# The mixer's input products woven into its scan, with the keys of the 8-token blocks on GpSimd

## The chip, the cores and the metric

The kernel runs as one program on 1 core of a Trainium2 chip. The metric is device time in microseconds (us) of one execution, as the median of several runs. Lower is better.

## The reference, cut to what matters

The reference is an encoder trunk of two layers over 256 tokens of width 1024, all in fp32. Each layer has a mixer, a feed-forward part (dense in layer 0, top 2 of 8 experts in layer 1) and a gated embedding. The change is in the mixer alone:

```python
u = rmsnorm(h, norm_mix[i])
proj = (u @ w_in[i]).astype(f32)          # gq gk gv gr glr hq hf_f hf_b hv hr
# two head groups, GLA (4 heads, key 64) and HGRN2 (4 heads, key 128), two directions each
def step(state, inp):                      # chunks of 64 tokens
    b = jnp.cumsum(g_c, axis=-2)
    o_inter = einsum('bhck,bhkv->bhcv', q_c * exp(b), state)
    decay = exp(where(mask, b_t - b_s, 0.0)) * mask
    scores = einsum('bhtsk,bhsk->bhts', q_c[..., None, :] * decay, k_c)
    o = o_inter + einsum('bhts,bhsv->bhtv', scores, v_c)
    ...
o_gla, o_hg = bidir_gla(...), bidir_gla(...)
y = o * rsqrt(mean(o * o) + 1e-5) * w * silu(gate)     # per head, gates gr and hr
h = h + concat(y_gla, y_hg) @ w_out[i]
```

## The kernel before, in words

Weights come as units of 1 MB (128 partitions x 2048 fp32). SP loads a unit into one of six slots of `ring` (`load`, L420 to L425), ScalarE copies its high part into `W` (`high`, L963), VectorE subtracts that to get the low part (`low`, L1385), and TensorE multiplies in three passes, high x high, high x low, low x high (`three`, L538). `W` has three places, so unit n+3 may be copied only once TensorE has used unit n; `follow` (L968) is that wait and the copy. A product of one unit is 48 matmuls.

The mixer is written out by hand in each engine's own order; an engine works through its list strictly in turn and waits on semaphores.

- `PROJ` (L43) is the order of the 19 input products (17 units, and two small decay products from the low-rank gate). In it the output gates gr and hr come first, then the HGRN2 queries and forget gates, then the GLA part and the values. `project` (L603) does all of them on TensorE, and `PROJ_BANK` places them in turn in the eight PSUM banks. On ScalarE and VectorE the loop over `PROJ` in `mixer` (L1025, L1493) takes each result out of PSUM, activates it and splits the next unit.
- `scan` (L634) follows once all values are there. The scan has six units of 128 key channels: units 0 and 1 hold two GLA heads each, units 2 to 5 one HGRN2 head each. For a unit VectorE forms differences of cumulated log decays for blocks of 8, 16 and 32 tokens (`difference`, L1462), ScalarE exponentiates them (L1070 to L1088), and GpSimd multiplies them by keys and queries (L1336 to L1367). For the blocks of 8 tokens VectorE does this itself (`diagonal`, L1485): it multiplies the queries' side and the keys' side each by the guard factor `SUB_SCALE` and by Q or K. The products lie in `X` and `X2`; `X` shares its memory with `W`, `X2` with `XH` and `XL`, so the scan begins only after the products.
- TensorE multiplies the products in 32 groups of scores (`scores`, L640), VectorE masks each group (`mask`, L1577) and adds its halves up (`add_up`, L1590), and TensorE multiplies the masked scores by the values (`weighted`, L648). `TAKEN` (L89) says after which group of scores a group is weighted. Groups 0 to 7 belong to unit 0, 8 to 15 to unit 1, then four groups to each unit.
- When the last group is weighted, ScalarE squares the head outputs, VectorE gates them (`gated`, L1568), and `mix_out` (L688) turns them and multiplies them by `w_out`. The first output units are copied and split at that point (L1095 to L1104, L1621 to L1625), not before.

The loads run ahead by six units; since nothing is split during the scan, the load queue stands still there.

## Time and profile before

| | |
|---|---|
| time, median of 3 runs | 1730.16 us (1726.85 to 1731.67) |
| the profiled execution: its time, its span | 1726.62 us, 1724.8 us |
| TensorE busy | 1666.7 us, 97% |
| VectorE, ScalarE, GpSimd busy | 1355.3, 1101.0, 124.9 us |
| mean granted TensorE clock | 0.972 |

The span is the time from the first to the last instruction of the execution that the profiler recorded. The page shows busy times of each engine; a TensorE record counts from its start to its modelled end, so neighbouring records overlap, and the distance between two starts is the pace. Layer 0's mixer products run from 16.6 us, its scan from 124 us; layer 1's products begin at about 460 us and its scan at 566 us. The profile's rows carry line numbers of the kernel before.

### The profile page before, as it was taken

The numbers are of one execution on the slowest core, as the hardware profiler recorded it, in microseconds if no ns is written. First come the engines' busy times: TensorE is split into PE (matmuls) and PEld (weight loads), VectorE is DVE, ScalarE is ACT, GpSimd is POOL, SyncE is SP. The second block draws the span as 40 slices with busy tenths as digits, with TensorE's granted clock in tenths as the row PEclk, the third lists the DMA queues.
The fourth block names the chain that finished last, engine by engine and source line by source line (L and its number), as shares of the span: only waits on it lengthen the run. The fifth ranks groups of instructions, "written<-read, shape, count | busy, mean of one in ns | idle before, by whom it ended". The sixth has DMA issues, their size and how long they took to land.

```text
span 1724.8 us, 25028 instructions
## 1 busy us (share of the span) xinstructions
PE 1666.7 (97%) x9492; PEld 1455.0 (84%) x9497; DVE 1355.3 (79%) x1288; ACT 1101.0 (64%) x1193; POOL 124.9 (7%) x160
## 2 busy tenths in 40 slices
PE   7999899999999889999999999999999999999996
PEld 7988799999999778878888888888888888888876
DVE  5586855555648877898898998998998988988975
ACT  6453554344745555777777777777777777777755
POOL 0026400000000940000000000000000000000000
PEclk9995999999999789999999999999999999999998
DMA  9530055565564004899999999999999999999970
GB/s 321 178 123 1 25 195 184 182 195 171 152 185 153 1 1 147 318 359 354 374 360 346 374 357 342 370 356 352 364 365 348 358 342 374 356 343 381 352 272 25
DMA packets 180917, 446.46 MB, mean 259 GB/s; under 512 B 8044, under 2 KB 82424, under 8 KB 180856
## 3 DMA queue, kind: packets, MB, share of 16 engines
q1 hardware_dynamic: 180856, 445.61, 72.6%
q8 instruction: 42, 0.69, 0.2%
q14 instruction: 19, 0.16, 0.0%
HBM read 444.54 MB, written 1.05 MB: 258 GB/s over the span
## 4 chain that ended last, share of the span: by engine, by line
PE 83%; DVE 10%; ACT 4%; issue 2%; DMA 0%; SPq 0%; DVEq 0%; ACTq 0%
PE bank L540 25%; PE bank L542 25%; PE bank L541 24%; DVE W L1389 3%; PE bank L645 2%; PE bank L658 2%; ACT W L966 2%; PE bank L783 2%; PE bank L793 1%; DVE X L1473 1%; DVE X L1587 1%; PE bank L597 1%; DVE X L1595 0%; PE bank L559 0%; PE bank L812 0%
## 5 line engine op out<-in xcount | busy, mean ns | idle before, releaser
L1389 DVE TENSOR_TENSOR W<-ring,W 128x2048 fp32r<-128x2048 f32 x421 | 963.0, 2289 | 242.6 <-ACT W L966 240.5
L966 ACT ACTIVATE W<-ring 128x2048 fp32r<-128x2048 f32 x421 | 806.5, 1918 | 335.6 <-PE bank L542 334.5
L540 PE MATMUL bank<-W,VH 128*128 128x512 f32 x896 | 351.8, 393 | 1.2 <-DVE W L1389 1.2
L542 PE MATMUL bank<-W,VL 128*128 128x512 f32 x896 | 349.2, 390 | 0.0
L541 PE MATMUL bank<-W,VH 128*128 128x512 f32 x896 | 348.8, 389 | 0.0
L540 PE MATMUL bank<-W,HH 128*128 128x512 f32 x536 | 210.4, 392 | 1.1 <-DVE HL L1799 1.1
L542 PE MATMUL bank<-W,HL 128*128 128x512 f32 x536 | 208.8, 390 | 0.0
L541 PE MATMUL bank<-W,HH 128*128 128x512 f32 x536 | 208.7, 389 | 0.0
L540 PEld LDWEIGHTS bank<-W,VH 128*128 128x128 f32 x896 | 168.2, 188 | 36.4 <-issue 2.0
L542 PEld LDWEIGHTS bank<-W,VL 128*128 128x128 f32 x896 | 168.2, 188 | 35.4
L541 PEld LDWEIGHTS bank<-W,VH 128*128 128x128 f32 x896 | 168.3, 188 | 33.9
L540 PE MATMUL bank<-W,XH 128*128 128x256 f32 x448 | 128.6, 287 | 4.4 <-DVE XL L1419 2.9
L542 PE MATMUL bank<-W,XL 128*128 128x256 f32 x448 | 127.5, 285 | 0.0
L541 PE MATMUL bank<-W,XH 128*128 128x256 f32 x448 | 127.5, 285 | 0.0
L540 PEld LDWEIGHTS bank<-W,HH 128*128 128x128 f32 x536 | 100.7, 188 | 21.9 <-DVE W L1389 1.9
L542 PEld LDWEIGHTS bank<-W,HL 128*128 128x128 f32 x536 | 100.6, 188 | 21.5
L541 PEld LDWEIGHTS bank<-W,HH 128*128 128x128 f32 x536 | 100.7, 188 | 20.1
L540 PE MATMUL bank<-UH,W 128*128 128x256 f32 x352 | 99.7, 283 | 0.0
L542 PE MATMUL bank<-UH,W 128*128 128x256 f32 x352 | 99.6, 283 | 0.0
L541 PE MATMUL bank<-UL,W 128*128 128x256 f32 x352 | 99.6, 283 | 0.0
L540 PEld LDWEIGHTS bank<-W,XH 128*128 128x128 f32 x448 | 86.6, 193 | 7.1 <-DVE W L1389 5.6
L542 PEld LDWEIGHTS bank<-W,XL 128*128 128x128 f32 x448 | 86.7, 193 | 0.0
(263 smaller groups left out, 2306.8 us busy)
## 6 DMA issues: line engine op xcount, KB each, us to landing
ring<-in_w_exp_gate_dram SPq DMA_DIRECT2D x112, 1024.0 KB, 5.7
ring<-in_w_exp_up_dram SPq DMA_DIRECT2D x112, 1024.0 KB, 5.3
ring<-in_w_exp_down_dram SPq DMA_DIRECT2D x112, 1024.0 KB, 5.5
ring<-in_w_in_dram SPq DMA_DIRECT2D x34, 1024.0 KB, 6.0
ring<-in_w_dense_gate_dram SPq DMA_DIRECT2D x11, 1024.0 KB, 5.3
ring<-in_w_dense_up_dram SPq DMA_DIRECT2D x11, 1024.0 KB, 5.4
ring<-in_w_dense_down_dram SPq DMA_DIRECT2D x11, 1024.0 KB, 5.2
ring<-in_w_out_dram SPq DMA_DIRECT2D x8, 1024.0 KB, 5.4
```

Of the source, the lines that this page charges most:

```text
L540: mm(out, left[0], right[0], start=start, stop=False, skip_group_check=True)
L541: mm(out, left[0], right[1], start=False, stop=False, skip_group_check=True)
L542: return mm(out, left[1], right[0], start=False, stop=stop, skip_group_check=True)
L597: mm(psum[bank][:, :], ZB[:, 0:P], ZB[:, :], start=True, stop=True, skip_group_check=True)
L645: last = mm(psum[4 + n % 4][:, c * P:(c + 1) * P], k_ap, q_ap, start=True, stop=True)
L658: last = mm(o, masked_scores(L, n)[:, c * P:(c + 1) * P], V[:, s, head * P:(head + 1) * P], start=(part == 0 and c == 0), stop=(part == 1 ...
L783: last = mm(psum[2 + k // 4][:, (k % 4) * P:(k % 4 + 1) * P], part[:, t, k * P:(k + 1) * P], PICK[:, t, :], start=(t == 0 and part is NH), ...
L793: last = nc.tensor.transpose(psum[2 + m // 4][:, (m % 4) * P:(m % 4 + 1) * P], HS[:, m // 4, (m % 4) * P:(m % 4 + 1) * P], ident)
L966: fn(W[:, n % SPLIT_RING, 0, :], ring[:, n % RING, :], ACT.Copy).then_inc(high_ready, 1)
L1389: tt(W[:, s, 1, :], ring[:, n % RING, :], W[:, s, 0, :].bitcast(F32), ALU.subtract).then_inc(split_ready, 1)
L1473: last = tt(both_ways(xb, (2 + part) * 2 * T + role * T, m, 0), both_ways(G, first + u * T, m, step), part_of(G, first + u * T + m - 1 + role,
L1587: tt(masked_scores(L, n)[:, 0:w], psum[4 + n % 4][:, 0:w], CST[:, O_MASK + PART_OF[g] * 512:][:, 0:w], ALU.mult).then_inc(masked, 1)
```

## The change: what it does

The order of the products is turned round: low-rank gate, GLA query, key, decays and value first, then the HGRN2 parts, and the output gates last. `project` and `scan` become one list, `project_and_scan`, in which groups of scores and weighted groups stand between the products. VectorE's and ScalarE's lists are written out anew to match. The decay products move from `X` and `X2` into slots 3 to 5 of `ring` (`decays`), so the input units use slots 0 to 2 alone; masked scores go into `hn`, the squares into `XH`, the gated outputs into `SR`. The output gates are copied out of PSUM and go through Silu at the end. Three output units are copied and split between the last groups. The fourth waits for the last scores before its load. The keys' side of the 8-token blocks is multiplied on GpSimd, and its guard factor goes into the exponential as a bias. The warm-up products ahead of the scan are gone. Shortened to its core:

```diff
+LN_SUB_SCALE = -9.704060527839234
-PROJ = [("gr", 0, "tok", "a"), ("gr", 1, "tok", "a"), ("hr", 0, "tok", "a"), ("hr", 1, "tok", "a"),
...
+PROJ = [("glr", 0, "low", "v"), ("gq", 0, "col", "v"), ("gk", 0, "col", "v"), ("z", 0, "decay", "v"), ("z", 1, "decay", "v"),
+        ("gv", 0, "tok", "v"), ("gv", 1, "tok", "a"), ("hq", 0, "col", "s"), ("hq", 1, "col", "s"), ("hff", 0, "col", "s"),
+        ("hff", 1, "col", "s"), ("hfb", 0, "col", "s"), ("hfb", 1, "col", "s"), ("hv", 0, "tok", "a"), ("hv", 1, "tok", "v"),
+        ("gr", 0, "tok", "a"), ("gr", 1, "tok", "a"), ("hr", 0, "tok", "a"), ("hr", 1, "tok", "a")]
+PROJ_BANK = {s[:2]: b for s, b in zip(PROJ, (4, 5, 6, 7, 0, 5, 6, 3, 4, 2, 3, 4, 2, 3, 4, 3, 4, 3, 4))}
...
+SLOT_CYCLE = (2, 0, 1, 3, 4, 5)
...
+        def decays(u, a):
+            half = 2 * u + a // 4
+            return ring[:, 3 + half % 3, (a % 4) * 2 * T:(a % 4 + 1) * 2 * T].rearrange("p (d t) -> p d t", d=2)
+        softplus = ring[:, 5, 0:4 * T]
+        def masked_scores(n):
+            return hn[:, :, :].rearrange("p t d -> p (t d)")[:, (n % 4) * 512:(n % 4 + 1) * 512]
...
             for n, u in enumerate(UNITS):
+                if u[0] == "out" and u[2] == 3:
+                    sp.wait_ge(score_full, (u[1] + 1) * NGROUP)
                 load(n, source(u))
...
+                # TensorE, project_and_scan
+                part_of_proj("glr", 0)
+                part_of_proj("gq", 0)
...
+                part_of_proj("hq", 1)
+                scores(0, 1, 2)
+                part_of_proj("hff", 0)
+                weighted(0, 1, 2)
+                scores(3, 4, 5)
+                part_of_proj("hff", 1)
+                weighted(3, 4, 5)
+                scores(6, 7, 8)
+                part_of_proj("hfb", 0)
+                weighted(6, 7, 8)
+                scores(9, 10, 11)
+                part_of_proj("hfb", 1)
+                weighted(9, 10, 11)
+                scores(12, 13, 14)
+                part_of_proj("hv", 0)
+                weighted(12, 13, 14)
+                scores(15)
+                part_of_proj("hv", 1)
+                weighted(15)
+                part_of_proj("gr", 0)
+                scores(16, 17)
+                part_of_proj("gr", 1)
+                weighted(16, 17)
+                scores(18, 19)
+                part_of_proj("hr", 0)
+                weighted(18, 19)
+                scores(20, 21)
+                part_of_proj("hr", 1)
+                weighted(20, 21)
+                scores(22, 23)
+                for g in range(24, NGROUP, 2):
+                    weighted(g - 2)
+                    scores(g)
+                    weighted(g - 1)
+                    scores(g + 1)
...
+                # ScalarE: unit(x) is follow(x), copy of the unit three after x
+                def near(u):
+                    n = L * 6 + u
+                    act.wait_ge(diff_ready, 4 * n + 1)
+                    level(u, 0)
+                    act.wait_ge(diff_ready, 4 * n + 2)
+                    fn(decays(u, 1), decays(u, 0), ACT.Exp, scale=-1.0, bias=LOG_SCALE[:, 0:1]).then_inc(exp_ready, 1)
+                    fn(decays(u, 0), decays(u, 0), ACT.Exp).then_inc(exp_ready, 1)
+                    act.wait_ge(diff_ready, 4 * n + 3)
+                    level(u, 1)
...
+                near(0)
+                unit("hq", 0)
+                far(0)
+                near(1)
+                unit("hq", 1)
+                unit("hff", 0)
+                far(1)
+                query(0)
+                query(1)
+                unit("hff", 1)
...
+                fn(G[:, :, 2:6, :], G[:, :, 2:6, :], ACT.Ln).then_inc(logf_ready, 1)
+                take_tokens("hv", 0)
+                unit("hv", 0)
+                edges(1)
+                near(2)
+                far(2)
+                unit("hv", 1)
+                near(3)
+                take_tokens("gr", 0)
+                unit("gr", 0)
+                edges(2)
+                far(3)
+                take_tokens("gr", 1)
+                unit("gr", 1)
+                near(4)
+                take_tokens("hr", 0)
+                unit("hr", 0)
+                far(4)
+                take_tokens("hr", 1)
+                unit("hr", 1)
+                near(5)
+                head_squares(L, 0, 0)
+                head_squares(L, 1, 1)
+                far(5)
+                for t in range(NT):
+                    last = fn(SR[:, t, :], SR[:, t, :], ACT.Silu)
+                last.then_inc(gates_ready, 1)
...
+                # GpSimd, ahead of the 16-token level
+                        if i == 1:
+                            pool.wait_ge(exp_ready, 10 * n + 3)
+                            x1 = decays(u, 1)
+                            nc.gpsimd.tensor_tensor(x1, x1, K[:, :, u, :], ALU.mult).then_inc(own_keys_ready, 1)
...
                 def diagonal(u):
+                    x0 = decays(u, 0)
+                    stt(x0, x0, SUB_SCALE, part_of(Q, u * T, [[0, 2], [1, T]]), ALU.mult, ALU.mult).then_inc(diag_ready, 1)
-                    stt(xb[:, 1, :, :], xb[:, 1, :, :], SUB_SCALE, K[:, :, u, :],
-                        ALU.mult, ALU.mult).then_inc(diag_ready, 1)
...
+                # VectorE: blocks(g) masks and adds up, low(base + n) splits input unit n
+                totals(0)
+                difference(0, 0)
+                low(base + 6)
+                difference(0, 1)
+                low(base + 7)
+                diagonal(0)
+                difference(0, 2)
+                scaled("hq", 0)
+                difference(1, 0)
+                difference(1, 1)
+                low(base + 8)
+                diagonal(1)
+                scaled("hq", 1)
+                blocks(0, 1, 2)
+                low(base + 9)
...
+                blocks(12, 13, 14)
+                bounded(1)
+                low(base + 14)
+                dve.wait_ge(logf_ready, L + 1)
+                link(chunk_sums(range(2, 4)))
+                totals(1)
+                difference(2, 0)
+                difference(2, 1)
+                blocks(15)
+                diagonal(2)
+                difference(2, 2)
+                value("hv", 1)
+                low(base + 15)
+                difference(3, 0)
+                difference(3, 1)
+                low(base + 16)
+                blocks(16, 17)
+                diagonal(3)
+                link(chunk_sums(range(4, 6)))
+                totals(2)
+                difference(3, 2)
+                low(base + 17)
+                blocks(18, 19)
+                difference(4, 0)
+                difference(4, 1)
+                low(base + 18)
+                blocks(20, 21)
+                diagonal(4)
+                difference(4, 2)
+                low(base + 19)
+                blocks(22, 23)
+                difference(5, 0)
+                difference(5, 1)
+                blocks(24, 25)
+                diagonal(5)
+                difference(5, 2)
...
-                low(last_unit + 1)
                 for b in range(4):
                     scaled_low(("yT", L), b, 4 + b, lambda k: (C_GON if k < 4 else C_HON) + L)
-                low(last_unit + 2)
-                low(last_unit + 3)
```

## Rows read from the trace of the kernel before

**Rows 1.** Page: busy time of each engine, and the chain that ended last.
```profile
PE 1666.7 (97%) x9492; PEld 1455.0 (84%) x9497; DVE 1355.3 (79%) x1288; ACT 1101.0 (64%) x1193; POOL 124.9 (7%) x160
...
PE 83%; DVE 10%; ACT 4%; issue 2%; DMA 0%; SPq 0%; DVEq 0%; ACTq 0%
```

**Rows 2.** Windows, layer 0: stretch, length, busy by engine, granted clock, DMA share, GB/s.
```profile
16.60:28.60 12.00, 11.99 (x100) 11.99 (x101) 7.85 (x17) 10.32 (x18) 0.00 (x0) 1.00 1.10 351
28.60:116.00 87.40, 85.46 (x703) 84.46 (x702) 58.04 (x72) 49.03 (x48) 0.00 (x0) 1.00 0.66 204
...
124.00:148.00 24.00, 19.28 (x103) 17.36 (x103) 19.09 (x29) 11.69 (x37) 22.09 (x29) 0.64 0.00 1
...
172.00:200.00 28.00, 21.67 (x168) 20.45 (x167) 24.45 (x40) 15.79 (x61) 21.19 (x26) 0.94 0.01 1
```

**Rows 3.** Windows of 2 us in layer 1's scan, columns as above.
```profile
590.00:592.00 2.00, 0.00 (x1) 0.00 (x0) 2.00 (x5) 1.53 (x4) 1.86 (x3) 0.87 0.00 0
592.00:594.00 2.00, 1.92 (x7) 1.70 (x8) 2.00 (x5) 1.06 (x3) 2.00 (x4) 0.50 0.00 0
```

**Rows 4.** Groups on VectorE: line, tiles, shape, count, busy us, mean ns, idle before.
```profile
L1389 DVE TENSOR_TENSOR W<-ring,W 128x2048 fp32r<-128x2048 f32 x421 | 963.0, 2289 | 242.6 <-ACT W L966 240.5
L1473 DVE TENSOR_TENSOR X<-G 128x256 f32<-128x256 f32 x72 | 50.8, 746 | 0.1
L1587 DVE TENSOR_TENSOR X<-bank,CST 128x512 f32<-128x512 f32 (+1 forms) x64 | 39.3, 616 | 36.9 <-PE bank L645 32.4 <-PE bank L658 2.8 <-issue 1.6
...
L1595 DVE TENSOR_TENSOR X<-X 128x256 f32<-128x256 f32 x32 | 14.6, 458 | 0.0
L1480 DVE TENSOR_TENSOR X<-G 128x512 f32<-128x512 f32 x12 | 12.5, 1043 | 0.0
...
L1490 DVE SCALAR_TENSOR_TENSOR X<-X,K 128x512 f32<-128x512 f32 x12 | 11.3, 940 | 0.0
```

**Rows 5.** Timeline of VectorE, both layers: start us, length us, line, count, idle before.
```profile
32.02 2.29 DVE L1389 TENSOR_TENSOR W<-ring,W 128x2048 fp32r<-128x2048 f32 x1 [2.46 <-ACT W L966]
...
116.42 0.76 DVE L1473 TENSOR_TENSOR X<-G 128x256 f32<-128x256 f32 x2
...
131.32 1.81 DVE L1473 TENSOR_TENSOR X<-G 128x256 f32<-128x256 f32 x2
...
206.92 2.28 DVE L1389 TENSOR_TENSOR W<-ring,W 128x2048 fp32r<-128x2048 f32 x1
...
465.52 2.29 DVE L1389 TENSOR_TENSOR W<-ring,W 128x2048 fp32r<-128x2048 f32 x1 [1.12 <-ACT W L966]
```

**Rows 6.** Groups on ScalarE, columns as for VectorE.
```profile
L966 ACT ACTIVATE W<-ring 128x2048 fp32r<-128x2048 f32 x421 | 806.5, 1918 | 335.6 <-PE bank L542 334.5 <-DMA ring<-in_w_in_dram 1.1
...
L1076 ACT ACTIVATE X<-X 128x256 f32<-128x256 f32 x72 | 26.0, 409 | 74.2 <-DVE X L1473 74.1
L1087 ACT ACTIVATE X<-G,TOT 128x64 f32<-128x64 f32 x96 | 24.0, 332 | 0.0
```

**Rows 7.** Timeline of ScalarE, layer 0.
```profile
110.56 1.06 ACT L1065 ACTIVATE hn<-hn 128x1024 f32<-128x1024 f32 x1
...
200.47 3.70 ACT L966 ACTIVATE W<-ring 128x2048 fp32r<-128x2048 f32 x2
```

**Rows 8.** Groups on GpSimd.
```profile
L1342 POOL TENSOR_TENSOR X<-X,K 128x256 f32<-128x256 f32 x48 | 44.2, 921 | 509.2 <-ACT X L1076 509.2
...
L1342 POOL TENSOR_TENSOR X<-X,Q 128x512 f32<-128x512 f32 x12 | 16.1, 1340 | 0.0
```

**Rows 9.** Timeline of TensorE: scan at full clock, first output product of each layer.
```profile
197.78 0.83 PE L658 MATMUL bank<-V,X 128*128 128x128 f32 x6
198.45 1.06 PE L645 MATMUL bank<-X 128*128 128x128 f32 x8
...
210.13 0.36 PE L540 MATMUL bank<-W,XH 128*128 128x256 f32 x1 [0.47 <-DVE XL L1419]
...
650.04 0.35 PE L540 MATMUL bank<-W,XH 128*128 128x256 f32 x1 [0.48 <-DVE XL L1419]
```

More of the change, by code:

```diff
@@ new lines, in edges, with level @@
+                def edges(pair):
+                    us = slice(2 * pair, 2 * pair + 2)
+                    act.wait_ge(sums_ready, 3 * L + pair + 1)
+                    for d, place, c in ((0, 0, 1), (0, 3, 2), (1, 1, 2), (1, 2, 1)):
+                        fn(EF[:, d, us, place], TOT[:, d, us, c], ACT.Exp).then_inc(edge_ready, 1)
+                def level(u, i):
+                    for role in range(2):
+                        v = decays(u, 2 + i)[:, role, :]
+                        fn(v, v, ACT.Exp, scale=1.0 if role else -1.0).then_inc(exp_ready, 1)
@@ new lines, in mixer @@
+                unit("gq", 0)
+                if L == 0:
+                    for layer in range(DEPTH):
+                        fn(PH[:, layer, :, :],
+                           take(("pT", layer), 1 + layer)[:, :].rearrange("p (a n) -> p a n", a=2),
+                           ACT.Copy).then_inc(xh_ready, 1)
+                unit("gk", 0)
+                soft = softplus.rearrange("p (d u t) -> p d u t", d=2, u=2)
+                data(act, ("z", 1, L))
+                if L:
+                    act.wait_ge(split_ready, U0[("in", L, "glr", 0)])
@@ new lines, in value, with scaled @@
+                def value(part, piece):
+                    bank, _ = of_bank(part, piece)
+                    c = (0 if part == "gv" else 512) + piece * FG
+                    for t in range(NT):
+                        last = ts(V[:, t, c:c + FG], bank[:, t * FG:(t + 1) * FG], STAT[:, 2, 3 * L, t:t + 1], None, ALU.mult)
+                    last.then_inc(emptied["v"], 1)
+                def scaled(part, piece):
+                    _, two = of_bank(part, piece)
+                    us = slice(2 + 2 * piece, 4 + 2 * piece)
+                    to = Q[:, us, :] if part == "hq" else G[:, 0 if part == "hff" else 1, us, :]
+                    tt(to, two, roots, ALU.mult).then_inc(emptied["s"], 1)
```

549 lines of the change are left out of this document (264 added, 285 removed).

## The prediction

> **What bounds the kernel now.** Read first the page's busy times with its chain of waits: TensorE is busy 97% of the span and carries 83% of the chain; VectorE carries 10%, ScalarE 4% [rows 1]. That is a mean. The change touches only the mixer of each layer, so the stretches come next [rows 2]. While the 17 input products run (layer 0: 16.6 to 116), TensorE is full (85.5 of 87.4 us), ScalarE is busy 49 us, VectorE 58, GpSimd not at all. In the scan (124 to 200) it turns round: GpSimd 22 of 24 us, VectorE 19 of 24, DMA nothing, and TensorE does short products in gaps, for a time at half clock (granted 0.64 in the first stretch, 0.94 in the last). One stage leaves idle what the other needs. What a perfect overlap would be worth is the difference between TensorE's work and the time taken: 16.5 products of 48 records at 0.1216 us (85.46/703, [rows 2]), 5.8 us each, make 96 us; 384 scan records at 0.112 us (six in the 0.67 us between two starts, [rows 9]) make 43 us; with the small products some 141 us, against 193.5 us from 16.6 to the first output product at 210.13 [rows 2, 9]. So up to some 43 us a layer is there. The question is how much the new orders on VectorE and ScalarE, which both work strictly in turn, let through.
>
> **The change, step by step.** I follow one layer by the order of each queue until the first output product, which begins at 210.13 in layer 0 and 650.04 in layer 1 [rows 9]. Prices: a high copy on ScalarE 1.9 us, a low split on VectorE 2.3 (2.2 back to back) [rows 4, 6]; the two exponentials of a level 0.7, near (two levels and the two 128x512 of the own blocks) 2.4, far (a level, two 128x256 of the chunk and eight 128x64 pieces) 3.2 [rows 6]; a difference pair 0.76 with GpSimd still [rows 5].
>
> *Beside GpSimd.* The same pair took 1.81 us beside GpSimd [rows 5], about 0.5 more for each instruction; the 128x512 difference averages 1.04, the 128x512 multiplies 0.94 [rows 4]. No row shows a split of 128x2048 beside GpSimd, because the splits lay in the other stage. Either the surcharge is per instruction (a split 2.3 + 0.6 = 2.9) or in proportion (2.3 x 1.81/0.76 = 5.5). Below that, no gain is possible: nothing shortens a split. I take 2.9, because the long multiplies rose by about as much as the short differences. The Trainium skill (SBUF — State Buffer, Who interferes with whom) says that a VectorE instruction with two SBUF inputs and a GpSimd instruction that reads SBUF lock each other out for a whole instruction, and do not share; by it a split waits for one GpSimd instruction (0.9 us by [rows 8]) and then runs at full speed. That is the per-instruction reading, and the rows' 0.5 agrees; by the proportional one the sum would end some 36 us later.
>
> *To the softplus.* The decay products move to the front. Layer 0: the split of unit 3 ended at 34.3 [rows 5] behind a Silu table (1.28) and an eviction (0.72) that are no longer ahead of it, so 32.3; then root spread, decay input, query, split 4, two embedding splits, keys and decays in VectorE's order (0.5+0.4+0.7+2.2+1.3+1.3+1.7) to 40.2, and the three softplus functions with two table loads, 5.6 (the last ends 1.06 after 110.56, [rows 7]): 45.8. Layer 1: split 2 ends at 467.8 [rows 5], split 3 at 470.1; key product, keys and decays to 477.4; softplus 483.0.
>
> *From there (0) to the third group's masks.* VectorE alone sets the pace: sums and totals 4.8 (111.62 to 116.42, [rows 5, 7]), first differences 1.3, split 2.2, difference 0.8, split 2.9, one multiply 0.9 (the key multiply that stood beside it, 0.94 [rows 4], six a layer, is gone), differences 1.2 + 2.2 + 1.3, two query evictions 1.2, split 2.9, multiply 0.9, three masks with their sums (0.6 and 0.46 [rows 4]) 3.0: 25.5. The constant as a bias costs ScalarE no instruction.
>
> *TensorE's stretch.* Scores wait for masks, and so does TensorE, some 3 us here; then three products and 96 scan records: 3 x 5.8 + 96 x 0.112 = 28.2, to 53.7. VectorE's and ScalarE's work for it ends before it is asked for.
>
> *To the split of unit 14.* Eviction 0.7, bounding 3.1 (nine instructions, as before), split 2.3, masks 1.5, bounding 3.1, Ln 1.9, a value eviction 0.8, copy 1.9, split 2.3: 17.6, to 71.3. Here VectorE's order puts the group-15 masks behind chunk sums, so TensorE waits some 5 us.
>
> *Splits 15 to 19, the step that decides.* ScalarE now stands between VectorE's instructions: a far or near, an eviction, the copy, and only then may VectorE split and go on to masks and the next differences. Unit 2: sums 2.7, differences 1.3 + 1.2, masks and multiply 1.5, difference 1.2, far 3.2, copy 1.9, split 2.9: 15.9. Unit 3: difference 0.8, near 2.7, eviction 0.8, copy 1.9, split 2.6, masks 1.9, multiply 0.6, sums 2.7, difference 0.8, far 3.2, eviction 0.8, copy 1.9, split 2.9: 23.6. Unit 4 the same with one pair of masks (1.0) more and no sums: 21.9. Together 61.4, to 132.7. TensorE's share of a turn is two products and 48 records, 17 us, so TensorE waits 5 us in each. GpSimd's turn, with the added key multiply at 1.34 and thirteen others of 0.4 to 1.34 [rows 8], is some 12 us of 22: hidden; uncovered it would cost its 1.34 in each of six units.
>
> *The end.* Last unit: masks 1.0, differences 0.8, near 2.4, two sets of squares 2.1, masks and multiply in between, difference, far 3.2 (10.7), GpSimd's last six multiplies 3.7, scores, masks, weighted products 3.1 (17.5); the late Silu of the output gates (table 1.28, two of 1.0) runs beside GpSimd, costs nothing as long as it does, else 3.4. Root, normalising, first split 5.6: 23.1. Gone from here are the two copies of 3.70 at 200.47 and the split at 206.92 [rows 5, 7], now done during the scan. That is 155.8; I add 2.0 for some 25 hand-overs at 0.08 (a copy's 1.92 against its pace of 1.81): 157.8.
>
> *Costed at nothing.* Three ring slots instead of six: a load is issued when split n-3 is done and lands some 6 us later, at least 9 us ahead of its copy. The fourth output unit waits in SP's queue for all scores, with the next layer part's loads behind it: needed 17 us after the first output product. Other places for squares, softplus and gates; copies in place of four Silus; the warm-up products gone (6.4 us, in cover).
>
> **The sum.** Layer 0: 45.8 + 157.8 = 203.6 against 210.1, 6.5 us less. Layer 1: 483.0 + 157.8 = 640.8 against 650.0, 9.2 less. What follows is unchanged. The profiled execution took 1726.62 us (span 1724.8), 3.5 below the median 1730.16; 1726.6 - 15.7 = 1710.9, plus 3.5: **1714**.
>
> **Rivals.**
> *The overlap is full.* If ScalarE runs ahead so that the hand-overs hide, TensorE's 141 us bound: some 43 us a layer, 1644. For it: the idle of [rows 2]; against it: the queues' order. Half of it gives 1680.
> *Splits slow down beside GpSimd, slower than before.* Place: the seven splits 7, 8 and 15 to 19 on the chain. Price: 5.5 instead of 2.9, 18 us a layer: 1750. It turns the sign when those seven average above 2.9 + 7.9/7 = 4.0 us.
> *The clock.* In [rows 3] TensorE idled 2 us and then ran at 0.50. If each of five waits a layer is followed by a whole product at half clock (5.8 more), the first counts in full, the others beyond 5 us of slack: some 15 a layer, 1744. Against it: 0.94 in the last stretch with 128-row scores and many gaps [rows 2].
> *Nothing gained.* Hand-overs of 0.4 instead of 0.08 eat the 8 us a layer, or GpSimd, with one more multiply, ends last: 1730.
>
> **How the numbers follow.** No change is within 0.3%, 5.2 us, 1725 to 1735. Forecast 0.52 (its own range 1702 to 1726: 0.46 faster, 0.06 same); full or half overlap 0.15, all faster; slow splits 0.15 (0.12 slower, 0.03 same); clock 0.08 (0.06, 0.02); nothing 0.10 (0.07 same, 0.03 slower). Faster 0.61, same 0.18, slower 0.21. The range takes in half overlap's upper part and the lower part of the two slow cases: 1688 to 1742.
>
> **What would show it.** First output products near 203.6 and 640.8 after the start; splits of the second half near 2.9 us with VectorE idle before them, released by ScalarE's copy; TensorE idle some 5 us before weighted products, released by masks; clock near 1. A mean of 4 us in those splits, or a granted clock near 0.5 in the products after waits, would show the forecast wrong to the slow side; TensorE without idle in the products between, to the fast side.

## The result, and the profile after

The changed kernel took 1723.74 us, median of 15 runs (1720.3 to 1726.6), beside 1730.65 us (1725.39 to 1734.83) of the kernel before in the same rounds: a ratio of 0.9965, 95% interval 0.9954 to 0.9976, some 6 us faster. A second set of rounds later gave 0.9966 (0.9955 to 0.9976). The forecast was 1714 us, 16 us faster: the side was right, the size was not, and the traces show that more than the size was missed.

The page of the changed kernel, its busy line, its row of granted clocks (40 slices of 43 us, tenths of full speed) and its chain by engine, to be read against [rows 1]:

```profile
PE 1637.8 (95%) x9434; PEld 1439.9 (83%) x9437; DVE 1341.4 (78%) x1285; ACT 1110.7 (64%) x1216; POOL 151.2 (9%) x172
...
PEclk9898899999999889999999999999999999999999
...
PE 80%; DVE 10%; ACT 6%; issue 3%; POOL 0%; DMA 0%; SPq 0%; DVEq 0%; POOLq 0%; ACTq 0%
```

The span is 1724.8 us, the same as before. TensorE is busy 29 us less, and GpSimd 26 us more with twelve multiplies more (172 instructions instead of 160). The first output products begin here (timeline of TensorE; [rows 9] has 210.13 and 650.04):

```profile
210.75 0.47 PE L567 MATMUL bank<-W,XH 128*128 128x256 f32 x1
...
651.17 0.47 PE L567 MATMUL bank<-W,XH 128*128 128x256 f32 x1
```

So the profiled execution shows no gain in the mixers at all, where 6.5 and 9.2 us were forecast. It was near the upper end of its set (1726.45 us), and the profiled execution of the kernel before near the lower end of its own (1726.62). What moves within the sets is the mean granted clock: 0.974 to 0.981 in the runs of the changed kernel, 0.969 to 0.976 in those of the kernel before. At the same mean clock, over all rounds, the two stand together: at 0.974 the changed kernel took 1726.5 to 1727.3 us and the kernel before 1727.5 to 1729.8, at 0.976 1726.3 to 1726.9 and 1723.6 to 1726.1. So the measured gain goes with a higher mean clock. These are means of whole runs: they don't show where the 6 us lie, and no run isolates them.

The forecast's steps against the first trace of the changed kernel, us, each counted from the end of the one above it:

| step | forecast | layer 0 | layer 1 |
|---|---|---|---|
| to the end of the softplus | 45.8 / 483.0 | 43.3 | 484.3 |
| to the third group's masks | 25.5 | 29.4 | 29.4 |
| TensorE's stretch (three products, 96 scan records) | 28.2 | 33.4 | 33.1 |
| to the split of unit 14 | 17.6 | 17.4 | 17.4 |
| splits 15 to 19 | 61.4 | 59.8 | 59.8 |
| the end, to the first output product | 23.1 + 2.0 | 27.4 | 27.1 |
| first output product | 203.6 / 640.8 | 210.75 | 651.17 |

The forecast's times for layer 1 are counted on the clock of the kernel before. In the changed kernel layer 1 would also have to start 6.5 us earlier, so by the forecast's own sum its first output product belongs at 634.3 us, and 640.8 was the wrong sign to look for. From the softplus on the two layers missed by about the same, 167.5 and 166.9 us against 157.8.

Three steps are long, by 3.9, 5.0 and 2.2 us a layer; the step that was called the deciding one is 1.6 us short. Here are its five splits on VectorE, with the idle time ahead of each and what ended it (timeline, layer 0):

```profile
137.27 2.38 DVE L1507 TENSOR_TENSOR W<-ring,W 128x2048 fp32r<-128x2048 f32 x1 [4.33 <-ACT W L1031]
146.61 2.29 DVE L1507 TENSOR_TENSOR W<-ring,W 128x2048 fp32r<-128x2048 f32 x1 [3.32 <-ACT W L1031]
...
160.65 2.36 DVE L1507 TENSOR_TENSOR W<-ring,W 128x2048 fp32r<-128x2048 f32 x1 [5.85 <-ACT W L1031]
...
169.73 2.29 DVE L1507 TENSOR_TENSOR W<-ring,W 128x2048 fp32r<-128x2048 f32 x1 [3.32 <-ACT W L1031]
...
180.99 2.35 DVE L1507 TENSOR_TENSOR W<-ring,W 128x2048 fp32r<-128x2048 f32 x1 [5.83 <-ACT W L1031]
```

VectorE idles 3.3 to 5.9 us ahead of each, for ScalarE's copy, and then splits at its old speed (2.29 in [rows 5]). GpSimd has finished ahead of two of them. Beside the other three it is GpSimd that waits: its multiply of 128x128 takes 0.40 us by itself and 2.45 where it began 0.19 us behind the split at 137.27 (timeline of GpSimd):

```profile
137.10 0.40 POOL L1482 TENSOR_TENSOR ring<-ring,EF 128x128 f32<-128x128 f32 x1
137.46 2.45 POOL L1457 TENSOR_TENSOR ring<-ring,EF 128x128 f32<-128x128 f32 x1
```

The first long step is VectorE's, beside GpSimd. Some of its instructions between the softplus and the masks:

```profile
51.54 1.84 DVE L1598 TENSOR_TENSOR ring<-G 128x256 f32<-128x256 f32 x2
53.30 3.38 DVE L1507 TENSOR_TENSOR W<-ring,W 128x2048 fp32r<-128x2048 f32 x1
56.60 1.22 DVE L1614 SCALAR_TENSOR_TENSOR ring<-ring,Q 128x512 f32<-128x512 f32 x1
...
61.90 2.39 DVE L1598 TENSOR_TENSOR ring<-G 128x256 f32<-128x256 f32 x2
64.21 2.83 DVE L1507 TENSOR_TENSOR W<-ring,W 128x2048 fp32r<-128x2048 f32 x1
...
70.39 0.68 DVE L1671 TENSOR_TENSOR hn<-bank,CST 128x512 f32<-128x512 f32 x1
71.00 1.75 DVE L1679 TENSOR_TENSOR hn<-hn 128x256 f32<-128x256 f32 x2
```

The second is TensorE's. It waits 3.4 us for those masks, and then this happens (windows of 5 us in layer 0: stretch, length, busy time and instructions of TensorE, its weight loads, VectorE, ScalarE, GpSimd, then granted clock, DMA share, GB/s):

```profile
65.00:70.00 5.00, 2.26 (x19) 2.05 (x18) 5.00 (x6) 3.77 (x3) 4.96 (x6) 0.94 0.37 83
70.00:75.00 5.00, 4.17 (x16) 3.71 (x17) 5.00 (x5) 0.00 (x0) 3.33 (x4) 0.50 0.36 127
75.00:80.00 5.00, 5.00 (x28) 4.78 (x27) 4.92 (x7) 2.02 (x8) 1.52 (x1) 0.50 0.68 200
80.00:85.00 5.00, 5.00 (x32) 5.00 (x32) 1.08 (x3) 3.66 (x9) 4.86 (x8) 0.70 0.74 222
85.00:90.00 5.00, 5.00 (x47) 4.76 (x45) 3.15 (x3) 3.77 (x4) 0.69 (x2) 1.00 0.00 0
```

From 70 to 80 us the granted clock is 0.50, the lower of the two levels (1.2 GHz), and TensorE gets through 16 and 28 records in windows that hold 43 to 47 at full clock.

### The profile page after: what moved, and what is told of

Same layout as the page of the kernel before. It is cut to its first block, busy times and chain, and to the rows that moved or that the text cites. A ratio compares the mean times of both kernels' runs of the same rounds, so it can differ in the third digit from the quotient of the medians.

```text
span 1724.8 us, 25077 instructions
## 1 busy us (share of the span) xinstructions
PE 1637.8 (95%) x9434; PEld 1439.9 (83%) x9437; DVE 1341.4 (78%) x1285; ACT 1110.7 (64%) x1216; POOL 151.2 (9%) x172
## 4 chain that ended last, share of the span: by engine, by line
PE 80%; DVE 10%; ACT 6%; issue 3%; POOL 0%; DMA 0%; SPq 0%; DVEq 0%; POOLq 0%; ACTq 0%
PE bank L567 24%; PE bank L569 24%; PE bank L568 24%; DVE W L1507 2%; ACT W L1031 2%; DVE ring L1598 2%; PE bank L849 2%; PE bank L680 2%; PE bank L859 1%; PE bank L696 1%; DVE hn L1671 1%; ACT ring L1144 1%; DVE ring L1614 1%; ACT ring L1123 0%; DVE G L1576 0%
## 5 line engine op out<-in xcount | busy, mean ns | idle before, releaser
L567 PEld LDWEIGHTS bank<-W,HH 128*128 128x128 f32 x536 | 100.7, 188 | 21.9 <-DVE W L1507 1.9
L696 PE MATMUL bank<-V,hn 128*128 128x128 f32 x320 | 53.4, 319 | 52.4 <-DVE hn L1671 30.9
L696 PEld LDWEIGHTS bank<-V,hn 128*128 128x128 f32 x320 | 47.6, 227 | 55.5 <-issue 55.5
```

Source lines behind the costliest of these rows:

```text
L567: mm(out, left[0], right[0], start=start, stop=False, skip_group_check=True)
L696: last = mm(o, masked_scores(n)[:, c * P:(c + 1) * P], V[:, s, head * P:(head + 1) * P], start=(g in FIRST_IN_BANK and c == 0), stop=(part ...
```

## The experiments

The clocks, spans and first output products named below come from the traces of these runs; ratios are against the kernel before in the same rounds.

| kernel | ratio (95% interval) | median, us |
|---|---|---|
| changed kernel | 0.9965 (0.9954 to 0.9976) | 1723.7 |
| own-block keys on VectorE | 0.9981 (0.9970 to 0.9992) | 1726.4 |
| first wait filled | 0.9932 (0.9918 to 0.9946) | 1717.6 |
| first masks early | 0.9908 (0.9894 to 0.9921) | 1712.6 |
| turns reordered | 0.9863 (0.9845 to 0.9882) | 1706.3 |
| end filled | 0.9970 (0.9954 to 0.9985) | 1723.8 |
| both orders | 0.9803 (0.9777 to 0.9830) | 1694.3 |
| both orders, late splits | 0.9727 (0.9711 to 0.9742) | 1681.9 |
| both orders, own-block keys on VectorE | 0.9749 (0.9733 to 0.9765) | 1686.1 |
| both orders, late splits, own-block keys on VectorE | 0.9708 (0.9690 to 0.9726) | 1678.6 |

**A second trace of each kernel.** No edit.

> The changed kernel once more, for a second trace. The first trace was of an execution at the slow end (span 1724.8 us, granted clock 0.974; its runs go from 1718.6 at 0.981 to 1724.8). Theory 'clock after waits': this execution differs from the first one only in stretches at half clock behind TensorE's waits: with a span near 1721 the first output products begin at about 208.5 and 648 us instead of 210.75 and 651.17, VectorE's splits and ScalarE's waits as before. Rival: the difference lies outside the mixers, and the first output product of each layer keeps its distance from the softplus (167.4 and 166.8 us).

Span 1722.6 us; first output products at 208.03 and 649.0 us. From split 5 to there layer 0 took 3.2 us less than in the first trace and layer 1 0.6 more, and the splits on VectorE were equal to 0.02 us. The granted clock between 70 and 90 us was 0.74 instead of 0.67, and 0.89 instead of 0.80 between 180 and 210. The clock theory fits layer 0; layer 1's mixer did not get shorter, although the theory had expected that. Most of what layer 0 gained lies in the end: from split 19 to the first output product it took 25.3 us at a mean granted clock of 0.92, where the first trace has 27.4 at 0.84. The last scores show it (TensorE, first trace, then second):

```profile
199.08 1.65 PE L680 MATMUL bank<-ring 128*128 128x128 f32 x6 [0.74 <-POOL ring L1457]
...
201.38 1.38 PE L680 MATMUL bank<-ring 128*128 128x128 f32 x6
```

```profile
197.99 0.94 PE L680 MATMUL bank<-ring 128*128 128x128 f32 x6 [0.74 <-POOL ring L1457]
...
199.20 0.83 PE L680 MATMUL bank<-ring 128*128 128x128 f32 x6
```

In three traces of the changed kernel (the third belongs to the pair run side by side, below) five of six ends took 27.1 to 27.4 us, at 0.84; the sixth is this one.

> The kernel before once more, for a second trace. Its first trace was at the fast end (span 1724.8 us; the runs of one set go from 1724.2 to 1732.8 with granted clocks 0.975 to 0.969). If the clock after waits makes the spread, a span near 1728 shows the scan of one or both layers 2 to 4 us longer at half clock, the input products and all of the later stages equal within 1 us.

Span 1725.8 us, again near the lower end, so it cannot show what was asked. The products began at 209.07 and 651.02: 1.1 us earlier and 1.0 later than in [rows 9]. That is how far one trace of a mixer stands for another.

**Where the time to the first masks goes: GpSimd cut short.** One multiply is shown; the others of 128x256 and 128x512 are cut in the same way, and the kernel leaves out the rest of their columns:

```diff
-                        nc.gpsimd.tensor_tensor(x1, x1, K[:, :, u, :], ALU.mult)
+                        c = x1[:, :, 0:8]
+                        nc.gpsimd.tensor_tensor(c, c, K[:, :, u, 0:8], ALU.mult)
...
```

> The changed kernel, with GpSimd's multiplies of 128x256 and 128x512 cut down to their first 8 columns (the four small ones of the chunk edges stay); the decays are then not multiplied by keys and queries in the remaining columns. Only the mixers are compared. Theory 'contention': what lies between the softplus and the first masks (29.4 us, forecast 25.5) was lengthened by GpSimd beside VectorE: splits 7, 8, 9 (3.38, 2.83, 2.81 us), differences at 1.2 instead of 0.76 and more; here splits take 2.29, pairs 0.76 and the stretch 23 to 25 us; in the turns of splits 15 to 19 little changes (59 to 60 us), as they wait for ScalarE; the end is 3 to 4 us shorter through GpSimd's own last multiplies. Rival: the stretch was undersized by a miscount of instructions: it stays at 28 to 29 us with GpSimd short.

The same instructions of VectorE in that kernel (layer 0):

```profile
52.42 0.77 DVE L1599 TENSOR_TENSOR ring<-G 128x256 f32<-128x256 f32 x2
53.10 2.28 DVE L1508 TENSOR_TENSOR W<-ring,W 128x2048 fp32r<-128x2048 f32 x1
55.31 0.70 DVE L1615 SCALAR_TENSOR_TENSOR ring<-ring,Q 128x512 f32<-128x512 f32 x1
...
58.50 0.77 DVE L1599 TENSOR_TENSOR ring<-G 128x256 f32<-128x256 f32 x2
59.19 2.28 DVE L1508 TENSOR_TENSOR W<-ring,W 128x2048 fp32r<-128x2048 f32 x1
...
64.69 0.68 DVE L1672 TENSOR_TENSOR hn<-bank,CST 128x512 f32<-128x512 f32 x1
65.29 0.75 DVE L1680 TENSOR_TENSOR hn<-hn 128x256 f32<-128x256 f32 x2
```

The stretch took 21.9 us (44.16 to 66.04) instead of 29.4: 7.5 us were GpSimd's. Splits are back at 2.28, pairs at 0.77, sums at 0.75. The mask, which reads one input from PSUM, takes 0.68 with GpSimd at work or not. Sixteen instructions with both inputs in SBUF stand in the stretch from GpSimd's first multiply on, so the surcharge averages about 0.5 us. The Trainium skill (SBUF — State Buffer, Who interferes with whom) has VectorE contend with a GpSimd instruction that reads SBUF where the VectorE instruction takes two inputs from SBUF, and not where it takes at most one, unless it runs in a mode that uses both ports; the unchanged mask and the lengthened sums agree. By the same section of the Trainium skill issue order decides who blocks whom, so GpSimd can pay too, and its rows in the changed kernel show both cases. Its 128x512 multiply began 0.25 us ahead of split 7, and the split, which takes 2.28 us by itself, took 3.38. The next multiply met that split and took 2.78 us, where one of its form in the same stretch took 0.76.

```profile
51.46 0.76 POOL L1457 TENSOR_TENSOR ring<-ring,K 128x256 f32<-128x256 f32 x1 [51.03 <-ACT ring L1123]
...
53.05 1.47 POOL L1463 TENSOR_TENSOR ring<-ring,K 128x512 f32<-128x512 f32 x1
54.49 2.78 POOL L1457 TENSOR_TENSOR ring<-ring,K 128x256 f32<-128x256 f32 x1
```

TensorE no longer waits for the first masks, and its clock is 1.00 there. The turns took 56.4 us (59 to 60 expected) and the end 25.3, the time that the second trace of the changed kernel has with GpSimd at full length and about the same clock (0.91 here, 0.92 there), so GpSimd's share in the end is not shown. From the softplus to the first output product layer 0 took 151.9 us: 5.9 below the forecast's 157.8, where the changed kernel's 167.5 are 9.7 above. The rival, a miscount of instructions, is out.

**The clock by itself: the first wait filled.**

```diff
                 part_of_proj("hff", 0)
+                free(1)
+                turn_over(1, 15)
                 weighted(0, 1, 2)
```

> The changed kernel with 15 products of zeros (128x512 bf16, some 3 us, into a bank that is free) put into TensorE's wait ahead of the first weighted groups; nothing else. Theory 'clock': the wait of 3.4 us ahead of those groups lets the granted clock fall to 0.50 for the following 12 us, and that is the missing 5 us of TensorE's stretch (33.6 instead of 28.2). Filled, the clock stays at 1.0 there, the bound products end 5 us earlier in each layer, and since that stretch is on the path, the time falls by 8 to 10 us: 1714 to 1716 us. Rival: the stretch is set by VectorE's and ScalarE's list, not by TensorE: clock 1.0 but less than 2 us gained, 1722 to 1724 us.

```profile
70.00:75.00 5.00, 3.93 (x29) 2.79 (x28) 5.00 (x6) 0.00 (x0) 3.81 (x4) 1.00 0.47 165
75.00:80.00 5.00, 5.00 (x45) 4.88 (x42) 4.96 (x7) 1.68 (x6) 1.18 (x1) 1.00 0.61 165
80.00:85.00 5.00, 5.00 (x45) 4.88 (x45) 2.98 (x5) 4.97 (x11) 4.86 (x6) 1.00 0.82 246
```

The columns are those of the windows above. The clock stays at 1.00 and 45 products run where 28 ran. TensorE's stretch took 28.9 us (73.15 to 102.0), against a forecast of 28.2 and 33.4 in the changed kernel; the masks came no earlier (29.4 us). The first output products are 4.5 and 3.9 us nearer to split 5 than in the first trace (167.6 and 168.9 us; six mixers of the changed kernel have 168.9 to 173.4), and the time fell by 0.33%, 5.7 us. The stretch is on the path, and the clock was its missing term. The expected 8 to 10 us were somewhat too many.

**The clock at the end.**

```diff
                 scores(22, 23)
+                free(3)
+                turn_over(3, 30)
```

> The changed kernel with 30 products of zeros (128x512 bf16, 6.4 us at full clock, into a free bank) in TensorE's longest wait, the 7.35 us ahead of weighted group 22; nothing else. Theory 'clock': the end (27.4 us from the end of split 19 to the first output product, forecast 23.1 and a share of 2.0) is long because the last scores run at granted 0.50 to 0.61 behind that wait; filled, the masks of groups 22 to 25 come earlier and the end is some 24 to 25 us: 2 to 3 us a layer, 1717 to 1720 us. Rival: the end is set by ScalarE's exponentials, GpSimd's last multiplies and the chain of small steps behind them; half clock there hides beside them, less than 1 us a layer: 1722 to 1724 us.

In the changed kernel and in this one, from 180 to 190 us:

```profile
180.00:185.00 5.00, 1.05 (x5) 1.08 (x6) 4.01 (x6) 0.99 (x2) 3.52 (x4) 0.50 0.00 0
185.00:190.00 5.00, 4.65 (x25) 4.46 (x24) 2.74 (x5) 4.57 (x22) 4.47 (x5) 0.61 0.00 0
```

```profile
180.00:185.00 5.00, 4.14 (x25) 2.30 (x23) 4.05 (x6) 0.99 (x2) 3.52 (x4) 1.00 0.00 0
185.00:190.00 5.00, 3.33 (x30) 3.17 (x29) 4.99 (x8) 4.51 (x22) 4.58 (x5) 1.00 0.00 0
```

The clock was held there, the end shortened by 1.0 and 1.2 us against the first trace, and the time did not move beyond its interval. So half clock right behind this wait is worth little, as the rival has it. But the fill did not reach the last scores, behind a later wait for GpSimd: in layer 0 they ran as slowly as in the first trace, and that is where the second trace, without any edit, was shorter (TensorE in this kernel):

```profile
198.08 1.54 PE L680 MATMUL bank<-ring 128*128 128x128 f32 x6 [0.74 <-POOL ring L1459]
...
200.26 1.49 PE L680 MATMUL bank<-ring 128*128 128x128 f32 x6
```

That half clock hides in the whole of the end is therefore not shown; a fill of the last wait was not run.

**The order ahead of the first masks.**

```diff
                 difference(1, 0)
+                blocks(0, 1, 2)
+                low(base + 8)
+                scaled("hq", 1)
                 difference(1, 1)
-                low(base + 8)
-                diagonal(1)
-                scaled("hq", 1)
-                blocks(0, 1, 2)
                 low(base + 9)
+                diagonal(1)
...
-                near(1)
                 unit("hq", 1)
                 unit("hff", 0)
+                near(1)
```

> The changed kernel with VectorE's three masks of groups 0 to 2 and their sums put ahead of the difference (1,1), of split 8 and of the unit-1 query multiply, and ScalarE's copies of units 8 and 9 put ahead of near(1). Theory 'orders': the masks end near 65 us instead of 72.7, TensorE does not wait 3.4 us at 67 and the clock stays at 1.0 up to 85 us; 6 to 8 us a layer: 1708 to 1712 us. Rival: the work that was put back is late in its place (split 8 at some 68 us, unit 1's decays 4 us later), TensorE waits at the next groups instead and the clock falls there; at most 3 us a layer: 1718 to 1724 us.

9.9 us faster than the changed kernel by the ratios, just short of the expected range. TensorE no longer waits ahead of groups 0 to 2. It waits 2.2 us (layer 0) and 1.3 us (layer 1) ahead of groups 3 to 5 instead, and in layer 0 the clock then fell to 0.63 between 80 and 85 us. So the order theory holds, and a part of the rival with it.

**The order in the turns.** VectorE's list from split 14 on (ScalarE's eviction and copy for the next split each stand one place earlier, ahead of the near or far behind which VectorE waited):

```diff
-                low(base + 14)
                 dve.wait_ge(logf_ready, L + 1)
                 link(chunk_sums(range(2, 4)))
                 totals(1)
                 difference(2, 0)
+                blocks(15)
                 difference(2, 1)
-                blocks(15)
+                low(base + 14)
                 diagonal(2)
...
                 difference(3, 1)
-                low(base + 16)
                 blocks(16, 17)
+                low(base + 16)
                 diagonal(3)
+                difference(3, 2)
+                blocks(18, 19)
+                low(base + 17)
                 link(chunk_sums(range(4, 6)))
...
```

> The changed kernel with another order in the turns of splits 14 to 19 alone: ScalarE does the eviction and the copy for the next split one step earlier (ahead of the far or near exponentials behind which VectorE waited), VectorE does chunk sums and the group-15 masks ahead of split 14, and masks of pairs ahead of the split that stood before them. The same instructions. Theory 'hand-overs': the five waits of VectorE for ScalarE's copy (4.3, 3.3, 5.9, 3.3, 5.8 us in layer 0) and TensorE's waits (5.2, 4.8, 2.9, 7.4) are only lockstep; splits 15 to 19 take about 46 us instead of 59.9, first output product 12 to 15 us earlier a layer: 1694 to 1700 us. Rival 'contention and clock': what is gained comes back as longer splits beside GpSimd and products at half clock; less than 4 us a layer: 1716 to 1724 us.

17.6 us faster than the changed kernel, between the two expectations. VectorE's waits for ScalarE's copy are gone: from split 14 to 19 it has no idle time before a split. From the end of split 13 to that of split 19 it takes 58.1 us instead of 71.1. What is missing is in the splits themselves: 14 to 19 now last 2.55 to 3.35 us, 2.89 on average (15 to 19 took 2.33 in the changed kernel, 2.29 in [rows 5]), as VectorE works where it used to wait, beside GpSimd.

**Both orders, and what is left in them.**

> The two new orders together: the masks of groups 0 to 2 early (0.9908 of the kernel before by itself) and the turns of splits 14 to 19 in the other order (0.9863 by itself), against 0.9965 of the changed kernel. Theory 'two places, one after the other': the first saves time up to split 14, the second after it, so the gains add: 0.9965 - 0.0057 - 0.0102 = 0.9806, 1696 us. Rival: the turns are limited by what the first order moves later (unit 1's decays, split 9 and so on) or the clock takes it back: 0.984 to 0.986, 1702 to 1706 us.

0.9803 against the sum of 0.9806: the two places add. First output product of layer 0 at 192.85 us. VectorE's groups between 115 and 175 us, mean ns of one after the busy time:

```profile
L1598 DVE TENSOR_TENSOR ring<-G 128x256 f32<-128x256 f32 x24 | 17.8, 780 | 0.1
L1507 DVE TENSOR_TENSOR W<-ring,W 128x2048 fp32r<-128x2048 f32 x6 | 17.3, 2891 | 0.0
L1614 DVE SCALAR_TENSOR_TENSOR ring<-ring,Q 128x512 f32<-128x512 f32 x4 | 6.0, 1490 | 0.0
L1679 DVE TENSOR_TENSOR hn<-hn 128x256 f32<-128x256 f32 x6 | 5.0, 872 | 0.0
```

No idle time to speak of is left; the query multiply of the own blocks takes 1.49 us, where it took 0.70 in the changed kernel's turns. So VectorE should be the bound there, and that is tested from two sides. The splits of the second and third output unit put behind the low parts of the outputs:

```diff
-                low(base + 18)
...
-                low(base + 19)
...
                     scaled_low(("yT", L), b, 4 + b, lambda k: (C_GON if k < 4 else C_HON) + L)
+                low(base + 18)
+                low(base + 19)
```

> Both new orders (1694.3 us, 0.9803), and VectorE's splits of the second and third output unit behind its low parts of the gated outputs, instead of between the last groups. In the trace of both orders VectorE is busy without a gap from 115 to 175 us and these two splits take 3.35 and 2.55 there. Theory 'VectorE is now the bound in the turns': 4 to 6 us a layer less on its list, none of it coming back, since those products start 6 and 12 us after the first: 1683 to 1687 us. Rival: GpSimd's multiplies, which wait for VectorE's instructions as VectorE waits for them, or the clock set the end: at most 2 us a layer, 1690 to 1694 us.

1681.9 us, 0.76% less, slightly better than expected. From split 5 to the first output product layer 0 took 147.7 us instead of 153.9: the two splits (5.9 us) had cost the turns their full length, and behind them they cost nothing that shows.

**The part that the change is named for.** The key multiply of the own blocks back on VectorE, first in the changed kernel's order:

```diff
-                        if i == 1:
-                            pool.wait_ge(exp_ready, 10 * n + 3)
-                            x1 = decays(u, 1)
-                            nc.gpsimd.tensor_tensor(x1, x1, K[:, :, u, :], ALU.mult).then_inc(own_keys_ready, 1)
...
-                    fn(decays(u, 1), decays(u, 0), ACT.Exp, scale=-1.0, bias=LOG_SCALE[:, 0:1]).then_inc(exp_ready, 1)
+                    fn(decays(u, 1), decays(u, 0), ACT.Exp, scale=-1.0).then_inc(exp_ready, 1)
...
-                    x0 = decays(u, 0)
+                    x0, x1 = decays(u, 0), decays(u, 1)
+                    stt(x1, x1, SUB_SCALE, K[:, :, u, :], ALU.mult, ALU.mult).then_inc(own_keys_ready, 1)
```

> The changed kernel (1723.7 us, 0.9965 of the kernel before), with the keys' side of the 8-token blocks multiplied on VectorE again, with the guard factor in that multiply; all orders stay. Theory 'orders': this part is small; six 128x512 multiplies a layer of some 0.95 us come back into VectorE's list, those of units 0 and 1 ahead of the first masks (2 a layer), the others partly in VectorE's waits for ScalarE, so 2 to 5 us a layer: 1728 to 1733 us. Theory 'GpSimd': the added GpSimd multiply (1.3 to 1.7 us, six a layer) is what made the splits and differences before the first masks 3.9 us longer than forecast; without it the stretch to the first masks is no longer than 27 us and the time falls to 1717 to 1722 us.

1726.4 us, in neither range: the GpSimd theory falls, since the time rose by 2 to 3 us, and the other one asked for a little more. Split 7 went from 3.38 back to 2.28 us, but the first masks came only 0.5 us earlier. As the two ratios came from different rounds, the pair was run again side by side.

> The changed kernel, beside the next run on the same chip: some 0.9965 of the kernel before.

> The changed kernel with the own-block keys on VectorE and the guard factor in the multiply, beside the run before it. Theory 'hidden in either place': VectorE waits for ScalarE where the multiply would stand, and in the first turns the lock that it spares (split 7 at 2.28 instead of 3.38) pays for it; the two kernels are within 0.1% of one another. Rival: the part is worth the 0.16% that the two sets of runs showed, 2 to 3 us slower than the changed kernel.

0.9966 (0.9955 to 0.9976) and 0.9984 (0.9974 to 0.9994): the part is a gain of some 0.18%, 3 us, in the changed kernel's order, and the theory that it is hidden in either place falls. With the multiply on VectorE, splits 17 and 19 come 0.6 us later each, as it stands ahead of the differences for which ScalarE waits; against that stands the 0.5 us at the first masks. The mixers as a whole are no different in the traces: from split 5 to the first output product 170.2, 171.5, 172.3 and 173.4 us with it on VectorE, 168.9 to 173.4 in six mixers of the changed kernel. Where the 3 us of the timed runs lie stays open. Under the new orders the sign turns:

> Both new orders, and the keys' side of the 8-token blocks back on VectorE with the guard factor in that multiply. Where VectorE waited for ScalarE (the changed kernel) this cost 0.16% of the time. Theory 'VectorE is the bound': six more instructions of some 0.95 us a layer on the engine without a gap, less what GpSimd's multiply cost it by locking (a split of 3.4 instead of 2.3): 0 to 3 us a layer more, 1695 to 1700 us. Rival 'contention outweighs': each GpSimd multiply of 1.3 to 3.3 us delays VectorE by about as much as VectorE's own 0.95, so the part is worth nothing here or makes it slower: 1690 to 1694 us.

0.9749 against 0.9803: on VectorE the multiply is 9 us better, beyond the rival's range. VectorE's groups in the same stretch as above:

```profile
L1503 DVE TENSOR_TENSOR W<-ring,W 128x2048 fp32r<-128x2048 f32 x6 | 16.2, 2708 | 0.0
L1594 DVE TENSOR_TENSOR ring<-G 128x256 f32<-128x256 f32 x22 | 13.8, 666 | 0.0
L1676 DVE TENSOR_TENSOR hn<-hn 128x256 f32<-128x256 f32 x6 | 5.0, 869 | 0.0
L1610 DVE SCALAR_TENSOR_TENSOR ring<-ring,K 128x512 f32<-128x512 f32 x4 | 4.9, 1213 | 0.0
...
L1611 DVE SCALAR_TENSOR_TENSOR ring<-ring,Q 128x512 f32<-128x512 f32 x4 | 3.8, 948 | 0.0
```

The key multiply costs VectorE 1.21 us in each unit of this stretch. Against it, the query multiply behind it takes 0.95 instead of 1.49, a split 2.71 instead of 2.89, a difference 0.67 instead of 0.78. On GpSimd the same multiply took 1.45 to 3.34 us in these turns, while VectorE's instructions beside it were lengthened as well. The traces show 2.8 and 3.1 us a layer from split 5 to the first output product, half of it between splits 14 and 19, where VectorE does more instructions in 1.5 us less. As a whole the two traces are 5.9 us apart (spans 1690.4 and 1684.5). The ratios come from different rounds, with intervals of 0.27% and 0.16% to either side, so the other 3 us need not be there.

> Both new orders, the two late output splits, and the own-block keys back on VectorE. Theory 'VectorE is held by GpSimd in the turns': the two edits take away different things on VectorE's list (two splits among the last groups; six spells of locking, of which those in the turns and ahead of the first groups count), so they add: 0.9727 - (0.9803 - 0.9749) = 0.9673, 1673 us. Rival: both shorten the same last stretch, and the end is then set by scores, masks and small steps: 0.970 to 0.973, 1678 to 1683 us.

1678.6 us, 0.9708: the rival's range. The sum of 0.9673 rests on three ratios whose intervals together are about as wide as the miss, and the traces stand between the two: from split 5 to the first output product the two edits together save 8.5 and 7.1 us, where their single gains add up to 9.1 in either layer. So they overlap by 0.6 and 2 us in these traces; that the end is set by scores, masks and small steps is not shown. It is the fastest version, 2.9% below the kernel before, with the first output product of layer 0 at

```profile
184.47 0.47 PE L567 MATMUL bank<-W,XH 128*128 128x256 f32 x1
```

## Why the prediction was wrong in size

*What held.* That the lists of VectorE and ScalarE and not TensorE's work set the turns: 59.8 us against 61.4, released by ScalarE's copy as written, with VectorE idle 3.3 to 5.9 us ahead of the splits and TensorE 5.1, 4.8 and 2.9 us ahead of weighted groups. The size is partly luck: the sum held 13.9 us for the five splits, with a surcharge on each, and they took 11.7, because where they met GpSimd they were first; so the sign "near 2.9 us" missed, and the rest of the turns was 0.6 us longer than summed. The step to split 14 held (17.4 against 17.6). The rival of a full overlap is not what this kernel does. Its price does not follow from its own numbers: 193.5 less 141 is 52.5 us a layer, not 43. The fastest version has 26 of them in layer 0 (210.75 to 184.47). Splits that slow down beside GpSimd did not decide: 3.38 and 2.83 us for 7 and 8, 2.29 to 2.38 for 15 to 19, a mean of 2.55 over the seven, below the point of 4.0.

*To the third group's masks, 25.5 against 29.4: the first step that failed.* The price per instruction was right on average (about 0.5 us), but it was not put on every instruction. The pair behind split 6 stood in the sum at 0.8 and took 1.84; the last pair stood at 1.3 and took 2.39; the sums of the masks stood at the mean of [rows 4], 0.46 each, and took 0.91 and 1.75 for one and two. With GpSimd cut short the stretch is 21.9 us, so the whole surcharge is 7.5, of which the sum held 3.6. TensorE's wait of "some 3 us here" came (3.4 and 0.2 us in layer 0, 2.4 and 0.7 in layer 1); with GpSimd short there is none.

*TensorE's stretch, 28.2 against 33.4 and 33.1: the second.* The sum took the full-clock pace behind a wait, although [rows 3] show half clock behind an idle time of 2 us. The clock rival had the mechanism and the place ("the first counts in full", 5.8 us) but was given 0.08 and no place in the forecast's own sum. Filling the wait brought the stretch to 28.9. Behind the later waits the clock fell too (0.57 from 130 to 135 us, 0.53 from 150, 0.66 from 165, 0.50 from 180), and the turns kept their 59.8 us. So of the rival's 15 us a layer the runs show some 5 here, and its own terms give 9.0, not 15 (5.8, and 0.8 beyond the slack at each of the four other waits).

*The end, 25.1 with all of the 2.0 for hand-overs put here, against 27.4 and 27.1: the third.* It took 25.3 in layer 0 of the second trace, where the clock was higher. From GpSimd's last multiply to the first output product the first trace has 11.7 us and the second 10.1, against 8.7 summed: the sum held the last scores and weighted products at full clock, as in the second step. That is a comparison of traces of one kernel; no edit has shown it, and what makes up the 1.4 us that are left stays open.

*To the softplus.* Layer 0 was 2.5 us early: the softplus needed one table load (1.28) instead of the two counted, and the decays ahead of it were done 1.5 us sooner. Layer 1 was 1.3 late, 0.6 of it from layer 0.

*Costed at nothing.* The added GpSimd multiply does lie off the chain, and it is still not free: it delays what VectorE does beside it. In this order it gains 3 us by the timed runs, with both new orders it loses 9 (6 in the traces).

*From the trace to the median.* The forecast carried over the 3.5 us by which the profiled execution stood below the median. The changed kernel's median lies 2.7 us below its profiled execution. Trace against trace the sum of 1710.9 stands beside 1726.45: the miss there is 15.6 us, the whole of the forecast gain. That the median missed by 9.7 only is luck: it rests on where the two profiled executions stood in their sets.

## What to carry to other kernels

When work moves beside GpSimd, list every VectorE instruction in that stretch that reads two operands from SBUF, short ones included, and charge each; those that take one from PSUM need nothing. When TensorE is to wait on the path, charge the products behind the wait at half clock or fill the wait, and do neither where another engine's list is longer. A fill holds the clock where it stands: look at the next wait on the path too. And when two engines hand work to each other strictly in turn, try moving the copy that the other engine waits for ahead of the long functions before forecasting that the turn is the bound: here that, with the masks moved beside it, was worth three times the change itself, and under the new orders what an offloaded multiply is worth changed its sign.

## What was not expected of the hardware

GpSimd pays for a meeting as VectorE does, and in these rows the one that began later paid: split 7 took 3.38 us behind a multiply that began 0.25 us earlier, while a 128x128 multiply of 0.40 us took 2.45 behind a split that began 0.19 us earlier and lasted 2.38. So moving work to GpSimd can lengthen both. And waits of like length were not alike for the clock: 2.2 us ahead of groups 3 to 5 was followed by 0.63 in the trace of the early masks, while a wait of 2.3 us at the same place under both orders left it at 1.00.
